# Selection masks moved under the attention, the threshold search written out round by round, and ScalarE evicting the transposed probabilities of query tiles 2 to 6

**Profile.** One profiled execution on the slowest core, in us unless ns is written; L12 is line 12 of the kernel. 1 busy time (PEld: TensorE's weight loads), 2 busy tenths in 40 slices (PEclk: granted clock), 3 DMA queues, 4 the chain that ended last, 5 costly groups with the idle time before them and its releaser, 6 DMA issues.

```text
span 2302.4 us, 28445 instructions
## 1 busy us (share of the span) xinstructions
PE 1723.1 (75%) x9013; PEld 894.2 (39%) x9014; DVE 1071.1 (47%) x2310; ACT 629.3 (27%) x976; POOL 233.8 (10%) x365
## 2 busy tenths in 40 slices
PE   2499997456875550997879967999963556999984
PEld 2264553344331110565546533333323223333324
DVE  2501224893637898773211262333325954333325
ACT  1301121002535660662220141212112322211212
POOL 0000000000130000002420002110011002111003
PEclk9699998667996565998789977999975767999995
DMA  5400001001136760005750027976642008887536
GB/s 209 163 0 2 4 6 30 9 8 27 37 110 251 269 220 27 1 2 184 256 188 0 2 87 272 306 252 219 200 159 73 4 2 289 305 288 253 183 126 226
DMA packets 128452, 302.29 MB, mean 131 GB/s; under 512 B 29245, under 2 KB 71737, under 8 KB 122185
## 3 DMA queue, kind: packets, MB, share of 16 engines
q1 hardware_dynamic: 86033, 148.29, 19.5%
q0 software_dynamic: 35392, 127.38, 16.1%
q10 hardware_dynamic: 6912, 25.17, 2.7%
HBM read 457.97 MB, written 40.20 MB: 216 GB/s over the span
## 4 chain that ended last, share of the span: by engine, by line
PE 42%; DVE 12%; DMA 5%; issue 3%; ACT 2%; POOL 1%; DVEq 0%; POOLq 0%; SPq 0%; ACTq 0%
PE ps L2047 14%; PE ps L2061 7%; PE ps L1759 5%; PE ps L2032 2%; DMA arena<-y_rows,slots 2%; DMA arena<-in_w_up_dram 1%; PE ps L1640 1%; PE ps L1989 1%; PE ps L1698 1%; PE ps L1650 1%; PE ps L1672 1%; DVE arena L2572 1%; DVE arena L1420 1%; DVE hT L564 1%; PE ps L2038 1%
## 5 line engine op out<-in xcount | busy, mean ns | idle before, releaser
L2047 PE MATMUL ps<-arena,hT 128*64 x768 | 345.4, 603 | 22.3 <-DVE arena L2287 16.8
L2048 PE MATMUL ps<-arena,hT 128*64 128x512 f32 x768 | 345.5, 603 | 0.0
L2287 DVE COPY arena<-arena 128x4096 f32 x48 | 110.1, 2294 | 249.9 <-PE ps L2048 224.4
L2047 PEld LDWEIGHTS ps<-arena,hT 128*64 128x64 f32 x768 | 102.5, 138 | 226.4 <-issue 226.4
L2061 PE MATMUL ps<-arena,hT 128*64 x384 | 179.7, 612 | 5.9 <-DVE arena L2295 5.9
L2062 PE MATMUL ps<-arena,hT 128*64 128x512 f32 x384 | 179.7, 612 | 0.0
L437 PE MATMUL ps<-arena,hT 128*128 128x512 f32 (+5 forms) x576 | 172.9, 462 | 1.2 <-ACT arena L522 1.2
L437 PEld LDWEIGHTS ps<-arena,hT 128*128 128x128 f32 (+1 forms) x576 | 93.6, 183 | 75.4 <-issue 70.4
L1759 PE MATMUL ps<-hT,arena 128*128 128x352 f32 x384 | 116.9, 468 | 2.6 <-DMA arena<-in_w_out_dram 2.6
L1403 ACT ACTIVATE arena<-arena,ints 128x768 f32<-128x768 f32 (+2 forms) x96 | 99.1, 1033 | 59.0 <-DVE ints L1450 46.8
L2048 PEld LDWEIGHTS ps<-arena,hT 128*64 128x64 f32 x768 | 102.6, 139 | 0.0
(11 more groups left out here) (473 smaller groups left out, 2924.4 us busy)
## 6 DMA issues: line engine op xcount, KB each, us to landing
arena<-in_w_gate_dram SPq DMA_DIRECT2D x48, 1024.0 KB
arena<-in_w_up_dram SPq DMA_DIRECT2D x48, 1024.0 KB
arena<-in_w_down_dram SPq DMA_DIRECT2D x48, 1024.0 KB
arena<-in_w_gate_dram POOLq DMA_DIRECT2D x48, 1024.0 KB
arena<-in_w_up_dram POOLq DMA_DIRECT2D x48, 1024.0 KB
arena<-in_w_down_dram POOLq DMA_DIRECT2D x48, 1024.0 KB
arena<-in_w_ada_dram SPq DMA_DIRECT2D x40, 1024.0 KB, 5.0
y_rows<-hT ACTq DMA_DIRECT2D x48, 512.0 KB, 6.1
```

The lines of the kernel that those rows point to most:

```text
L2047: pe.matmul(ps[0:HP, 2 + k % 2, :], v.xt[:, k % 2, d, 0:HP], v.wa[:, bass.ds(slot + d * 512, 512)], start=(d == 0), stop=(d == DT - 1))
L2048: last = pe.matmul(ps[HP:P, 2 + k % 2, :], v.xt[:, k % 2, d, HP:P], v.wf[:, d * 512:d * 512 + 512], start=(d == 0), stop=(d == DT - 1))
L2287: mark(dve.tensor_copy(v.wf[:, 0:4096], v.wb[:, bass.ds(slot, 4096)]), s["dve_cg"], nth(i, k, 1) + base)
```

**Starting point.**

| | before |
|---|---|
| median of 3 runs | 2301.22 us (2296.34 to 2301.26) |
| profiled execution | 2304.09 us, span 2302.4 us, mean granted clock 0.837 |
| TensorE busy (PE) | 1723.1 us, 75% of the span |
| VectorE busy (DVE) | 1071.1 us, 47% |
| ScalarE busy (ACT) | 629.3 us, 27% |
| GpSimd busy (POOL) | 233.8 us, 10% |
| DMA | 302.29 MB, mean 131 GB/s |
| chain that ended last | PE 42%, DVE 12%, DMA 5%, issue 3%, ACT 2% of the span |

**Task.**

```python
sc = indexer_scores(qib, wib, ki_all)
sc = jnp.where(k_pos[None, None, :] <= pb[None, :, None], sc, -jnp.inf)
_, idx = lax.top_k(sc, n_keep)                  # n_keep = 256
k_sel, v_sel = gather_kv(idx)
return sparse_attend(qb, k_sel, v_sel, idx <= pb[None, :, None])
...
s = jnp.einsum('btkgd,btnkd->btkgn', qg, k_sel) * hd ** -0.5
s = jnp.where(valid[:, :, None, None, :], s, -jnp.inf)
pr = jax.nn.softmax(s, axis=-1)
o = jnp.einsum('btkgn,btnkd->btkgd', pr, v_sel)
```

**Change tried.** The search becomes a straight list of 32 rounds instead of a loop of 15 turns of two rounds. Its state is kept as the next candidate with one bit set ahead (`ahead`), written between the counts and the decision, so that a single shift-and-xor gives the next candidate; the separate words `cur`, `flip` and `bit`, the bit's shift and the widening of the decision to a whole word are gone. The selection is a function of four parts: those of tiles 2 and 3 run before the attention, those of tiles 4 to 7 and of the decoding rows run on VectorE between the pairs of tiles 2 to 6, one part after each pair. TensorE starts the attention when the first mask is there, and waits for the seventh only before the decoding scores. The transposed probabilities of tiles 2 to 6 are all evicted by ScalarE; tiles 0, 1 and 7 are shared as before. The second segment of gathered keys goes to places of its own (`KV_EARLY`), once four tiles' outputs and a fifth are done, and the slots of the later segments are reordered. The two halves of the output weights are loaded after four chunks of keys and after chunk 28 of 32.

```diff
--- before.py
+++ after.py
@@ -1167,7 +1167,7 @@
     v.one = m.small[:, 256:257]
     v.reln = m.small[:, 260:264]
     v.bound = m.small[:, 320:326]
-    v.cur, v.cand, v.flip, v.bit, v.sel = (m.ints[:, 8 * k:8 * k + 8] for k in range(5))
+    v.ahead, v.cand, v.sel = (m.ints[:, at:at + n] for at, n in ((0, 7), (8, 8), (32, 8)))
     v.ints7 = m.ints[:, 40:42]
     return v
 
@@ -1418,12 +1418,14 @@
     dve.tensor_scalar(m.rstd[:, 0:SEGW], v.iss, cand[:, 6:7], None, ALU.is_ge, ALU.add, accum_out=v.part[:, 0:1]).then_inc(s["dve_part"], 1)
     for i in range(2, ON_ACT):
         ch.go(dve.tensor_scalar(junk_at(m, i), mask_at(m, i), cand[:, i - 2:i - 1], None, ALU.is_lt, ALU.add, accum_out=v.cnt[:, i - 2:i - 1]))
-    ch.join()
+    if n:
+        following = 1 << (30 - n) if n < 31 else 0
+        ch.go(dve.tensor_scalar(v.ahead, v.cand[:, 0:7], (1 << (31 - n)) | following, None, ALU.bitwise_xor))
     dve.wait_ge(s["pe_cnt"], n + 1)
     ch.go(dve.tensor_scalar(v.sel[:, 6:7], m.ps[:, 0, 0:1], float(KEEP), None, ALU.is_ge))
+    ch.join()
     dve.wait_ge(s["act_cnt"], n + 1)
     ch(dve.tensor_tensor(v.sel[:, 0:6], v.cnt[:, 0:6], v.bound, ALU.is_le))
-    ch(dve.tensor_scalar(v.sel[:, 0:7], v.sel[:, 0:7], 31, 31, ALU.logical_shift_left, ALU.arith_shift_right))
 
 
 def last_tie(dve, ch, m, v, i):
@@ -1445,14 +1447,6 @@
 PENALTY = 3.4e38
 
 
-def decide_bit(dve, ch, m, s, v, n, bit, following):
-
-    ch.mark(dve.scalar_tensor_tensor(v.cand[:, 0:7], v.cur[:, 0:7], bit, v.flip[:, 0:7], ALU.bitwise_or, ALU.bitwise_xor), s["dve_cand"], n + 1)
-    ch.go(dve.tensor_scalar(following, bit, 1, None, ALU.logical_shift_right))
-    count_all(dve, ch, m, s, v, n)
-    ch(dve.scalar_tensor_tensor(v.cur[:, 0:7], v.sel[:, 0:7], bit, v.cur[:, 0:7], ALU.bitwise_and, ALU.bitwise_or))
-
-
 def vector_select(dve, ch, m, s, a, o):
     v, ps = index_views(m), m.ps
 
@@ -1460,19 +1454,18 @@
     for i in range(2, TT - 1):
         width = P * (i + 1)
         ch(dve.memset(v.bound[:, i - 2:i - 1], float(width - KEEP if i < ON_ACT else width - 2 * KEEP + 1)))
-    ch(dve.memset(v.bit, 1 << 30))
     ch.mark(dve.memset(v.cand, 0), s["dve_cand"], 1)
     count_all(dve, ch, m, s, v, 0)
-    ch(dve.tensor_scalar(v.cur[:, 0:7], v.sel[:, 0:7], -(1 << 31), None, ALU.bitwise_and))
-    ch(dve.tensor_scalar(v.flip[:, 0:7], v.sel[:, 0:7], 0x7FFFFFFF, -1, ALU.bitwise_and, ALU.bitwise_xor))
-    bits = v.bit[:, 0:1], v.bit[:, 1:2]
-    with dve.Fori(0, 15) as i:
-        start = ch.enter(i, 16)
-        for k in range(2):
-            decide_bit(dve, ch, m, s, v, i * 2 + (k + 1), bits[k], bits[1 - k])
-        ch.leave(start, 16, 15)
-    decide_bit(dve, ch, m, s, v, 31, bits[0], bits[1])
-    ch(dve.tensor_tensor(v.cand[:, 0:7], v.cur[:, 0:7], v.flip[:, 0:7], ALU.bitwise_xor))
+
+    ch(dve.tensor_scalar(v.ahead, v.sel[:, 0:7], -1.0, None, ALU.add))
+    ch.mark(dve.tensor_scalar(v.cand[:, 0:7], v.ahead, 1 << 30, None, ALU.bitwise_xor), s["dve_cand"], 2)
+    for n in range(1, ROUNDS):
+        count_all(dve, ch, m, s, v, n)
+        ins = dve.scalar_tensor_tensor(v.cand[:, 0:7], v.sel[:, 0:7], 31 - n, v.ahead, ALU.logical_shift_left, ALU.bitwise_xor)
+        if n < ROUNDS - 1:
+            ch.mark(ins, s["dve_cand"], n + 2)
+        else:
+            ch(ins)
     thr = v.cand.bitcast(F32)
     for i in range(ON_ACT, TT - 1):
         last_tie(dve, ch, m, v, i)
@@ -1488,21 +1481,33 @@
               s["dve_part"], 33)
     dve.wait_ge(s["pe_cnt"], 33)
     ch(dve.tensor_copy(v.part[:, 2:4], ps[:, 0, 0:2]))
-    for i in range(2, TT):
-        sample = i == TT - 1
-        sc = v.iss if sample else mask_at(m, i)
-        width = SEGW if sample else P * (i + 1)
-        t = thr[:, i - 2:i - 1]
-        eq, cum = m.at(SEL_EQ, width), m.at(SEL_CUM, width)
-        need = v.cnt[:, 7:8]
+    for i in (2, 3):
+        for part in range(4):
+            select_mask(dve, ch, m, s, i, part)
+
+
+def select_mask(dve, ch, m, s, i, part):
+
+
+    v = index_views(m)
+    sample = i == TT - 1
+    sc = v.iss if sample else mask_at(m, i)
+    width = SEGW if sample else P * (i + 1)
+    t = v.cand.bitcast(F32)[:, i - 2:i - 1]
+    eq, cum = m.at(SEL_EQ, width), m.rstd[:, 0:width]
+    need = v.cnt[:, 7:8]
+    if part == 0:
         if sample:
             ch(dve.tensor_scalar(need, v.part[:, 2:3], -1.0, float(KEEP), ALU.mult, ALU.add))
         else:
             ch(dve.tensor_scalar(cum, sc, t, None, ALU.is_gt, ALU.add, accum_out=need))
             ch(dve.tensor_scalar(need, need, -1.0, float(KEEP), ALU.mult, ALU.add))
         ch(dve.tensor_scalar(eq, sc, t, None, ALU.is_equal))
+    if part == 1:
         ch(dve.tensor_tensor_scan(cum, v.one.to_broadcast([P, width]), eq, v.part[:, 3:4] if sample else 0.0, ALU.mult, ALU.add))
+    if part == 2:
         ch(dve.scalar_tensor_tensor(eq, cum, need, eq, ALU.is_le, ALU.mult))
+    if part == 3:
         ch(dve.scalar_tensor_tensor(cum, sc, t, eq, ALU.is_gt, ALU.add))
         if sample:
 
@@ -1512,12 +1517,14 @@
         ch.mark(dve.tensor_scalar(sc, cum, -OFF, OFF, ALU.mult, ALU.add), s["dve_mask"], i - 1)
 
 
-SEL_EQ, SEL_CUM = 5640, 6672
+SEL_EQ = 9736
 
 
 
 PRB, PTB, PTB_ODD, DIAG, BCAST = 5640, 7688, 16096, 18144, 19168
-KV, KTC, QBLK, PNX, PTN, OSB = 21376, 25472, 27520, 27776, 27808, 27936
+KV, KTC, QBLK, PNX, PTN, OSB = 21376, 25472, 20704, 20960, 20992, 21120
+
+KV_EARLY = (19680, 27520, 28544, 0)
 PS_, PTS = 5640, 28064
 KTC_ODD = (9740, 14912)
 WOUT, WOUT2 = 0, ALLT + 5 * TOK
@@ -1532,7 +1539,9 @@
     v.p = [[m.at(x + 1024 * hh, 1024) for hh in range(2)] for x in (PRB, KTC)]
     v.pt = [m.at(x, 2, 8, P) for x in (PTB, PTB_ODD)]
     v.diag, v.bcast = m.at(DIAG, NH, P), m.at(BCAST, 512)
-    v.kv = [m.at(x, 4, PGS, P) for x in (KV, KV2, WOUT)]
+    kv = [[m.at(x + PGS * P * b, PGS, P) for b in range(4)] for x in (KV, KV2, WOUT)]
+    early = [m.at(x, PGS, P) for x in KV_EARLY]
+    v.kv = [kv[0], early] + [kv[(0, 2, 1)[n % 3]] for n in range(2, 4 * NSEG)]
 
     v.ktc_of = [[m.at(x + 512 * (b % 2), 512) for b in range(4) for x in [halves[b // 2]]] for halves in ((KTC, KTC + 1024), KTC_ODD)]
     v.ktc_half = [[m.at(x, 1024) for x in halves] for halves in ((KTC, KTC + 1024), KTC_ODD)]
@@ -1558,15 +1567,19 @@
 
 
 def half_turns():
-    at, turns = [0, 0], {}
+
+
+    count, held, turns = {"act_pt": 0, "dve_pt": 0}, [None, None], {}
     for n in range(PAIRS):
         blocks = n // 4 + 1
         for hh in range(2):
             parts = [(0, 0, 4), (1, 4, blocks - 4)] if blocks > 4 else [(hh, 0, blocks)]
             turns[n, hh] = []
-            for bank, first, count in parts:
-                turns[n, hh].append((bank, first, count, at[bank]))
-                at[bank] += 1
+            for bank, first, many in parts:
+                who = "dve_pt" if bank and not 2 <= n // 4 <= 6 else "act_pt"
+                count[who] += 1
+                turns[n, hh].append((bank, first, many, who, count[who], held[bank]))
+                held[bank] = who, count[who]
     return turns
 
 
@@ -1585,8 +1598,7 @@
     sp.wait_ge(s["dve_o"], TT - 1)
     sp.wait_ge(s["dve_steps"], step("dve_qblk"))
     for half in (1, 0):
-        if half == 0:
-            sp.wait_ge(s["pe_kv"], 4 * NCH - 2)
+        sp.wait_ge(s["pe_kv"], 4 if half else 4 * NCH - 4)
         if half == 0:
             sp.dma_start(v.wout[0], a["w_out"][0, 0:512].rearrange("(k p) n -> p k n", p=P)).then_inc(s["w_mix_in"], 16)
             continue
@@ -1605,13 +1617,16 @@
         half, seg, src = n // (2 * NSEG), n % NSEG, a["cache_k" if n % (2 * NSEG) < NSEG else "cache_v"]
         src = src[0].rearrange("n (r k) h d -> (n r) (k h d)", k=PGS)
         if n == 1:
+
+            pool.wait_ge(s["dve_o"], 5)
+        if n == 2:
             pool.wait_ge(s["dve_o"], TT - 1)
             pool.wait_ge(s["dve_steps"], step("dve_qblk"))
         if n >= 3:
             pool.wait_ge(s["pe_kv"], 2 * (n - 2))
         for b in range(4):
             col = (4 * half + b) * NSEG + seg
-            pool.indirect_dma_start(v.kv[n % 3][:, b].rearrange("p j d -> p (j d)"), None, src,
+            pool.indirect_dma_start(v.kv[n][b].rearrange("p j d -> p (j d)"), None, src,
                                     bass.IndirectOffsetOnAxis(ap=m.rows_past[:, col:col + 1], axis=0)).then_inc(s[f"kv_in{n % 3}"], 16)
 
 
@@ -1622,12 +1637,12 @@
 
 def chunk_of(v, n, b, g):
 
-    return v.kv[n // 2 % 3][:, b, CPG * (n % 2) + g, :]
+    return v.kv[n // 2][b][:, CPG * (n % 2) + g, :]
 
 
 def tensor_attend(pe, m, s, a, o):
     v, ps = attend_views(m), m.ps
-    pe.wait_ge(s["dve_mask"], 7)
+    pe.wait_ge(s["dve_mask"], 1)
 
     def products(n):
         i, g = n // 4, n % 4
@@ -1643,9 +1658,9 @@
 
     def turn(n, hh):
         pe.wait_ge(s["act_e"], 2 * n + hh + 1)
-        for bank, first, blocks, at in TURNS[n, hh]:
-            if at:
-                pe.wait_ge(s["dve_pt" if bank else "act_pt"], at)
+        for bank, first, blocks, _, _, held in TURNS[n, hh]:
```

(22 more changed lines are left out.)

**After the run.** Change in run time: -2.7%.

| | before | after |
|---|---|---|
| median of 3 runs | 2301.22 us (2296.34 to 2301.26) | 2238.82 us (2231.24 to 2240.26) |
| ratio to before | | 0.9727, 95% interval 0.9688 to 0.9766 |
| profiled execution | 2304.09 us, span 2302.4 us | 2231.24 us, span 2229.5 us |
| VectorE busy (DVE) | 1071.1 us | 1042.0 us |
| ScalarE busy (ACT) | 629.3 us | 643.0 us |

The account below looks back on a forecast made before the run. The prediction took three successive stages as bound by VectorE or what waits for it. Search 15, selection net 23.5, decoding requests 8 and 1 sum to 47.5 us, from 2301.2 to 2254 us, range 2238 to 2272.

Parts of the forecast that it names:

- Search: Search rounds on VectorE: 4.05 us a round, 17 us saved over 31 rounds, of which 15 us were booked.
- 2 us were kept back for the weight stream: In the search: weights must stream at about 320 GB/s, near a ceiling of 350, so 15 us booked instead of 17.
- Masks leave the path: Selection before the first attention scores: 34.5 us leave the path and return as VectorE work under tiles 2 to 6.
- Attention: Attention of the prompt: VectorE becomes the bound in tiles 3 to 5, with 19 us more work; growth 11 us.
- What handing the copies to ScalarE is worth: Evictions in the attention: about 15 us of work passes from VectorE to ScalarE, leaving VectorE 19 us more.
- Decoding requests: Decoding stage: TensorE's 8.07 us wait for the second key segment goes; earlier output weights give about 1 us more.
- The 1 us for the weights: Decoding requests: output weights requested earlier were to give about 1 us.
- The rival, TensorE's clock: Attention: waits on VectorE keep TensorE at its lower clock, kernel ends near 2345 us; chance of slower 0.02.

**Why the prediction was right, and where its terms were off.**

The kernel was forecast to fall from 2301.2 to 2254 us, with a range of 2238 to 2272, and fell to 2238.8, 0.8 us inside the range's lower edge. The range was barely wide enough: every term came out better than forecast, and up to the output projection the kernel gained 61.9 us where 47.5 were forecast. The main cause is that two pieces of VectorE work on the path became short or left it: the masks of tiles 4 to 7 and of the decoding rows moved under the attention, which saved 35.5 us ahead of it and lengthened it by 7.4 us together with the change of eviction (28.1 us net), and the search fell from 152.4 to 129.5 us (22.9 us). The decoding stage gave 9.9 us more. With all masks ahead again and ScalarE still evicting, the kernel took 2258.3 us where the kernel before took 2295.8 on the same chip (ratio 0.9827, 0.9794 to 0.986, against 0.9727 for the whole change); with only the old search put back it took 2258.8 (ratio 0.9842, 0.9808 to 0.9877). Each ratio is to the kernel before on the same chip; the whole change was measured on another chip than these two.

**Search, forecast 15 us, measured 22.9.** This step failed in size twice. A round of the search was put at 4.05 us; it is 3.87 us where nothing waits, against 4.61 before as the mean of a round with and one without the loop's turn. The forecast charged the round's new operation, which writes the next bit ahead, in full, but it starts together with the read of the last count's sum, as the wait that stood there moved behind it. Only three operations are left that follow one another between the last count and the next candidate. Second, 2 us were kept back for the weight stream. It went from 256 to 301 GB/s and added no wait: VectorE's waits for TensorE's sum were 5.5 us in two rounds before and 5.0 us in two rounds after. With only the loop written out, in the kernel before, the search was 6.4 us shorter; the other 16.5 us are the shorter decision.

The Trainium skill, "Advanced Engine Details and Errata", section Control Flow Timing, gives about 51 ns for an unconditional branch and 108 ns for a compare-and-branch. No run here times a branch alone; the whole turn, with the register work and waits around the branch, cost about 0.45 us every second round, several times that, and a whole turn is what a written-out loop saves.

**Masks leave the path, forecast 34.5 us, measured 35.5.** This step was right. The last microsecond: TensorE now computes the first scores while VectorE still makes tile 3's mask, so VectorE need not wait for them.

**Attention, forecast to grow by 11 us, measured 7.4.** The forecast made VectorE the bound under tiles 3 to 5. That was right for tiles 3 and 4, where it is busy for 15.57 of 16.50 and 17.42 of 18.30 us; in tile 5 TensorE is as full (17.80 and 17.79 of 19.10 us). VectorE's added work was forecast as 19 us and is 18.1 (101.2 to 119.3 us over the attention). Where it costs time was not foreseen: tiles 1 and 2 grew by 1.9 and 3.3 us, tiles 3 and 4 by 1.6 each, and tile 5 became 0.4 us shorter. In tile 2 no engine is full (VectorE 13.70, TensorE 13.46 of 16.10 us), and 1.8 us of the growth is TensorE's own busy time at a granted clock of 0.89 instead of 1.00. One number of the forecast was read from the wrong tile: the stretch in which VectorE was busy for 11.97 of 14.90 us was tile 3's, not tile 4's. Its own mask part (6.4 us) and copies (four of 0.69 us) give 15.6 us, which is what it measured; the forecast took those of the next tile and got 16.9. Tile 6 went from 22.1 to 20.6 us, although VectorE's work there grew from 16.88 to 18.63 us; with the masks ahead and ScalarE evicting it took 21.5, so the eviction alone shows 0.6 us of it, and the rest is open. Tile 7 went from 23.3 to 24.3 us in every kernel in which ScalarE evicts tiles 2 to 6; why was not looked into.

**What handing the copies to ScalarE is worth, forecast as 15 us of VectorE work less.** The sum was right as work and too small as time. The four combinations of the attention are 141.4 us (neither part), 139.0 (ScalarE evicts, masks ahead), 167.3 (eviction shared, masks under it) and 148.9 (both). With the masks under it the eviction is worth 18.4 us, without them 2.4; without the eviction the masks' move would have gained 9.6 us instead of 25.6. The trace of the kernel with the eviction shared shows TensorE waiting 12.5 us for VectorE's scores, against 2.3 us with ScalarE evicting, and VectorE waiting 7.3 us for the transposes it has to copy, against 1.5: each copy makes one of the two in-order engines wait for the other once more. Besides, TensorE's own busy time in the attention was 5.0 us longer (136.6 against 131.6) at a lower granted clock. How much of the 18.4 us each of the two makes was not separated.

**Decoding requests, forecast 9 us, measured 9.9: the size was right by luck, the reason wrong.** The forecast took 8 us for TensorE's wait of 8.07 us for the second segment of gathered keys, on the ground that the segment is requested earlier, and 1 us for output weights requested earlier. The wait did go, but not for that reason. With the segment's request put back to its old time the stage took 132.4 us, within the 131.1 to 135.1 us of the kernels with the early request, and the wait was 0.45 us. With the first half of the output weights requested at the same moment as well, as in the kernel before, the wait was 8.73 us and the stage took 143.1. The cause of the 8 us was 2.10 MB of weights on the DMA engines beside the gathers: these landed after 13.6 us with them and 6.7 without. The change moves these weights to a later point too, and the forecast gave that no value. It read the wait's end, the segment's DMA, and not what else was on the DMA engines until then. The 1 us for the weights cannot be confirmed: the wait of 2.62 us for their second half at the start of the output projection went, but the wait for the last segment of values just before it grew from 3.04 to 5.03 us. TensorE's busy time in the stage also fell, from 108.7 to 105.5 us, but it varied from 105.0 to 108.3 us between kernels with the same code there.

The Trainium skill, "DMA: Bandwidth & Descriptors", section Queues, rings and completion order, says that each DMA engine goes round-robin between the queues that have work for it, packet by packet. The trace of the kernel before is in line with it: in the 20 us in question the weights' queue took 48.7% of the engines' time and the gathers' queue 41.7%.

**The rival, TensorE's clock.** The forecast's strongest way to a slower kernel had TensorE at its lower level through the attention. It came for a few microseconds only: the granted clock was 0.50 in tile 0 and 0.81 in tile 1, as before, 0.89 in tile 2, where it had been 1.00, and 1.00 from tile 3 on. In tile 2 the stretch from 884 to 886 us ran at 0.50, right after 2 us in which TensorE was busy for 0.26 us; a like gap at the head of tile 3 (0.32 of 2 us) was followed by no fall. TensorE's busy time in tile 2 grew by 1.8 us. With the eviction shared, where TensorE idled more, the granted clock was 0.91, 0.92 and 0.92 in tiles 2 to 4, so even there most of the time passed at the upper level.

**The end.** From the output projection on, the code is the same. That part took 1103.2 us in the profiled execution of before and 1092.2 after, and between 1090.9 and 1103.2 over nine kernels; the 11 us between the two profiles count neither for nor against the change.

**What to carry to other kernels.**

Work that moves from an idle stretch under a busy stage is paid there by the engine it lands on, so first take from that engine what another can do: here the move gained 9.6 us alone and 25.6 us with 15 us of copies given away. The Trainium skill, "Perfetto Trace Analysis", section Optimization Strategy, says that interleaving regimes with different most-contended engines may help, and this case agrees: the move gained 9.6 us even with the copies left where they were. Where a wait ends with a DMA, look at what else the DMA engines carried until then before requesting it earlier: a transfer that nobody needs yet can be what makes it late. Here the stage was 10.7 us shorter with 2.10 MB of weights requested four chunks later, and no gain could be seen from requesting the keys earlier.

**What the runs showed of the hardware that was not expected.**

- One turn of VectorE's hardware loop cost about 0.45 us (rounds of 4.38 and 4.84 us by turns, all 4.38 when written out), 6.4 us over 15 turns.
- The granted clock was 0.50 in the attention's first 12 us both before, after 43.6 us of TensorE idle, and after, where the last idle time was 4.32 us but the engine had been busy for only 1.92 us of the 17 us up to 852.
- Gathers of 2 MB segments, four issues to a segment, landed 6.7 us after the issue (median of twelve) alone and 13.6 and 14.3 us beside 2.10 MB of weights from the other queue, although in the 20 us with 13.6 both together moved only 250 GB/s, less than the gathers alone (5.92 MB in 20 us, 296 GB/s).
